# The experts of a mixture layer in plain fp32 on four column groups of TensorE, with 96 places each

## What was changed

CAP is 96. The tokens and the weights are no longer split: XG, the hidden rows and the weights are plain fp32, the weights are read where the transfer put them. An item of the ring is now half the contraction rows of a chunk for gate and up together ("a", "b"), or the down rows ("d"), in two transfers of 1 MB. `columns` makes the product of one block of 128 contraction rows by 1024 weight columns: 96 tokens are three groups of 32, and the outputs go to four groups of 32 PSUM partitions, so that columns 768 to 1023 (for gate and up: the last 256 of the gate) of the three token groups lie in the fourth group of partitions of the two banks. ScalarE and VectorE put them back in place when they read the banks out. The list of slips is read four times, since the gates are also needed on the fourth group of partitions. For more than 96 tokens in an expert there are now 16 passes behind the branch, and 25 instead of 17 blocks of 96 rows are zeroed ahead, three to an item of the stream instead of two.

```diff
-CAP = 128
+CAP = 96
+CG = 32
...
-        HI = hi_lo("w_hi", HT0, NH, HALF)
         LO = [hi_lo(f"w_lo{n}", n * SLOT, SLOT) for n in range(NSLOT)]
-        XG = hi_lo("xg_hl", C0, 2, KT, CAP)
-        AT0 = hi_lo("at0_hl", C0 + 2 * KT * CAP, 2, 4, CAP)
-        mo0 = HT0 + NH * HALF
-        mo = cut(mo0, B0 + 6144)
-        PICK, SG1 = mo(TM, CAP), mo(512)
-        mo(2 * D + T)
+        XG, AT = at(C0, KT, CAP), (at(C0 + KT * P, 4, CAP), at(C0 + KT * P + 4 * P, 4, CAP))
...
-            zeros_after[NAMES.index("d0") + e // 2].append(e)
+            zeros_after[NAMES.index("d0") + e // 3].append(e)
 
...
-        items = [("g", 0), ("u", 0)]
+        items = [("a", 0), ("b", 0)]
         for c in range(1, NC_E):
-            items += [("g", c), ("u", c), ("d", c - 1)]
+            items += [("a", c), ("b", c), ("d", c - 1)]
...
-        FLIP_AT = {2 * items.index(("g", c + 1)): c for c in range(1, NC_E - 1)}
-        FLIP0 = 2 * items.index(("g", 1)) + 1
-        FLIP_AT[FLIP0] = 0
-        FLIP_AT[2 * items.index(("d", NC_E - 2))] = NC_E - 1
-        SC_AT = {4 + 2 * r: (r // TM, r % TM) for r in range(2 * TM)}
-        GT_AT = 2 * items.index(("g", 3))
-        XG_AT = 2 * items.index(("d", NC_E - 2)) + 1
-        LEAD = NH - 1
-        FIRST = NH - 1
-
-        def part_free(eng, n, turn, key):
-
-            if n in ends_bank:
-                kind, c = ends_bank[n]
-                got(eng, (key, "y", 1) if kind == "d" else (key, "gu", c, "gu".index(kind)), turn)
+        FLIP_AT = {items.index(("d", c - 1)): c for c in range(1, NC_E - 1)}
+        FLIP_AT[items.index(("a", 1))] = 0
+        SC_AT = {2 + r: (r // TM, r % TM) for r in range(2 * TM)}
+        GT_AT = items.index(("b", 3))
+        XG_AT = items.index(("d", NC_E - 2))
+
+        def part_free(eng, q, turn, key):
+
+            if q in ends_bank:
+                kind, c = ends_bank[q]
+                got(eng, (key, "y", 1) if kind == "d" else (key, "gu", c, 1), turn)
             else:
-                eng.wait_ge(S("part_used"), turn.count("part_used", sum(r not in ends_bank for r in range(n + 1))))
+                eng.wait_ge(S("part_used"), turn.count("part_used", sum(r not in ends_bank for r in range(q + 1))))
 
...
-                if key == "main_end":
-                    last = mm(p[:, :], lhsT=PICKTR[0:CAP, m * P:(m + 1) * P].bitcast(fp), rhs=YF[0:CAP, n * 512:(n + 1) * 512],
-                              start=True, stop=True)
-                for x in range(0 if key == "main_end" else 2):
-                    last = mm(p[:, :], lhsT=PICKTR[0:CAP, m * P:(m + 1) * P], rhs=YRHL[0:CAP, x, n * 512:(n + 1) * 512],
-                              start=(x == 0), stop=(x == 1))
+                last = mm(p[:, :], lhsT=PICKTR[0:CAP, m * P:(m + 1) * P], rhs=YF[0:CAP, n * 512:(n + 1) * 512],
+                          start=True, stop=True)
                 ready(last, (key, "sc", n, m))
 
+            def columns(wide_, narrow, xs, ws, first, last_):
+
+                for g in range(3):
+                    mm(wide_[CG * g:CG * g + CG, :], lhsT=xs[:, CG * g:CG * g + CG], rhs=ws[0], start=first, stop=last_,
+                       skip_group_check=True)
+                for g in range(2):
+                    a = mm(wide_[96:P, 256 * g:256 * g + 256], lhsT=xs[:, CG * g:CG * g + CG], rhs=ws[2],
+                           start=first and g == 0, stop=last_, skip_group_check=True)
+                for g in range(3):
+                    mm(narrow[CG * g:CG * g + CG, 0:256], lhsT=xs[:, CG * g:CG * g + CG], rhs=ws[1], start=first, stop=last_,
+                       skip_group_check=True)
+                return a, mm(narrow[96:P, 0:256], lhsT=xs[:, 2 * CG:3 * CG], rhs=ws[2], start=first, stop=last_,
+                             skip_group_check=True)
+
             def expert(turn, key):
-                def part(n):
-
-                    pe.wait_ge(S("lo"), turn.count("lo", n + 1))
-                    return w_hi(n), LO[e_slot(n // 2)][:, n % 2 * HALF:(n % 2 + 1) * HALF]
-
                 def flip(c):
 
-                    read_out(pe, (key, "gu", c, 1), turn)
+                    read_out(pe, (key, "gu", c, 0), turn)
                     p = unit(pe, (key, "aT", c), 6, turn)
                     for f in range(4):
                         last = transpose(p[:, f * CAP:(f + 1) * CAP], HID[0:CAP, f * P:(f + 1) * P], CAP)
                     ready(last, (key, "aT", c))
 
                 entry = list(uses)
-                for n in range(NPT):
-                    (kind, c), j = items[n // 2], n % 2
-                    if n < 2:
-                        pe.wait_ge(bank_free[7 - n], turn.value(entry[7 - n], turn.per[7 - n]))
+                for q in range(NI):
+                    kind, c = items[q]
+                    if q < 2:
+                        pe.wait_ge(bank_free[7 - q], turn.value(entry[7 - q], turn.per[7 - q]))
                     if kind == "d":
-                        if j == 0:
-                            read_out(pe, (key, "aT", c), turn)
-                            if c == 0:
-                                acc = [unit(pe, (key, "y", b), 4 + b, turn) for b in range(2)]
-                        hl = part(n)
-                        for f in (2 * j, 2 * j + 1):
-                            for b in range(2):
-                                o = f % 2 * D + b * 512
-                                last = three(acc[b][0:CAP, :], (AT[c % 2][:, 0, f], AT[c % 2][:, 1, f]),
-                                             [w_[:, o:o + 512] for w_ in hl],
-                                             c == 0 and f == 0, c == NC_E - 1 and f == 3)
-                                if c == NC_E - 1 and f == 3:
-                                    ready(last, (key, "y", b))
+                        read_out(pe, (key, "aT", c), turn)
+                        if c == 0:
+                            acc = [unit(pe, (key, "y", b), 4 + b, turn) for b in range(2)]
+                        pe.wait_ge(full[e_slot(q)], turn.weights(e_need(q)))
+                        s = at(e_slot(q) * SLOT, 4, D)
+                        for f in range(4):
+                            end = c == NC_E - 1 and f == 3
+                            wide_, last = columns(acc[0], acc[1], AT[c % 2][:, f],
+                                                  (s[:, f, 0:512], s[:, f, 512:768], s[:, f, 768:D]), c == 0 and f == 0, end)
+                            if end:
+                                ready(wide_, (key, "y", 0))
+                                ready(last, (key, "y", 1))
+                            if q == XG_AT and f == 2:
+                                flip(NC_E - 1)
                     else:
-                        if j == 0:
-                            p = unit(pe, (key, "gu", c, "gu".index(kind)), 2 * (c % 2) + "gu".index(kind), turn)
-                        hl = part(n)
+                        if kind == "a":
+                            ab = [unit(pe, (key, "gu", c, b), 2 * (c % 2) + b, turn) for b in range(2)]
+                        pe.wait_ge(full[e_slot(q)], turn.weights(e_need(q)))
+                        s = at(e_slot(q) * SLOT, 4, D)
                         for a in range(4):
-                            k = 4 * j + a
-                            last = three(p[0:CAP, :], (XG[:, 0, k], XG[:, 1, k]),
-                                         [w_[:, a * 512:(a + 1) * 512] for w_ in hl], k == 0, k == KT - 1)
-                            if n == FLIP0 and a == 1:
-                                flip(0)
-                                p = PS[units[(key, "gu", c, 0)][0]]
-                        if j == 1:
-                            ready(last, (key, "gu", c, "gu".index(kind)))
-                    if n not in ends_bank:
+                            k = a + 4 * (kind == "b")
+                            wide_, last = columns(ab[0], ab[1], XG[:, k], (s[:, a, 512:D], s[:, a, 0:256], s[:, a, 256:512]),
+                                                  k == 0, k == KT - 1)
+                            if k == KT - 1:
+                                ready(wide_, (key, "gu", c, 0))
+                                ready(last, (key, "gu", c, 1))
+                    if q not in ends_bank:
                         last.then_inc(S("part_used"), 1)
 
-                    if key == "over" and n in SC_AT:
-                        scatter(turn, key, turn, *SC_AT[n])
-                    if n in FLIP_AT and n != FLIP0:
-                        flip(FLIP_AT[n])
-                    if n == XG_AT:
+                    if key == "over" and q in SC_AT:
+                        scatter(turn, key, turn, *SC_AT[q])
+                    if q in FLIP_AT:
+                        flip(FLIP_AT[q])
+                    if q == XG_AT:
                         flip_rows(turn, key)
 
...
             def load_expert(e, q):
                 kind, c = items[q]
-                slot = at(e_slot(q) * SLOT, SLOT)
-                if kind == "d":
```

(237 more changed lines are left out.)

18 lines of the change are left out of this document (5 added, 13 removed).

## The program it belongs to

```python
D_MODEL, SEQ, N_EXPERTS, TOP_K, D_FF_EXPERT = 1024, 256, 8, 2, 3584
def moe_swiglu(h, w_router, w_gate, w_up, w_down):
    ...
    logits = (ht @ w_router).astype(jnp.float32)
    top_vals, top_idx = lax.top_k(logits, TOP_K)
    gates = jax.nn.softmax(top_vals, axis=-1)
    flat_e = top_idx.reshape(-1)
    order = jnp.argsort(flat_e)
    tok = order // TOP_K
    xs = ht[tok]
    group_sizes = jnp.bincount(flat_e, length=N_EXPERTS).astype(jnp.int32)
    g = lax.ragged_dot(xs, w_gate, group_sizes)
    u = lax.ragged_dot(xs, w_up, group_sizes)
    y = lax.ragged_dot(jax.nn.silu(g) * u, w_down, group_sizes)
    y = y * gates.reshape(-1)[order][:, None].astype(y.dtype)
    out = jax.ops.segment_sum(y, tok, num_segments=t)
    return out.reshape(bsz, s, d)
```

## Baseline

| | before |
|---|---|
| median of 3 runs | 1416.78 us (1416.54 to 1418.2) |
| span of the profiled execution | 1415.8 us |
| PE busy | 1393.3 us (98%) |
| DVE busy | 1149.6 us (81%) |
| ACT busy | 965.2 us (68%) |
| moved by DMA | 445.97 MB, mean 315 GB/s |
| expert weights | 168 transfers of 2048 KB, 9.2 to 9.3 us from issue to landing |
| chain that ended last | PE 90%, of it 81% of the span on line 442 |

### One profiled run, no edit

How to read it: one execution, slowest core, us unless ns; L and a number is a source line. 1 busy time by engine, 2 the same in 40 slices (tenths; PEclk the granted TensorE clock), 3 DMA queues, 4 the chain that set the end, 5 groups by cost and what they waited for, 6 DMA issues and landing times.

```text
span 1415.8 us, 20009 instructions
## 1 busy us (share of the span) xinstructions
PE 1393.3 (98%) x7562; PEld 1165.3 (82%) x7562; DVE 1149.6 (81%) x1153; ACT 965.2 (68%) x938; POOL 104.5 (7%) x122
## 2 busy tenths in 40 slices
PE   7999999999999999999999999999999999999998
PEld 4687899998868788888888888888888888888886
DVE  6885555555777998998898898899889889889985
ACT  5356544443775877877877787787787778777773
POOL 1743000000200500000000000000000000000110
PEclk9999999999999999999999999999999999999999
DMA  8447799543336899999999999999999999999991
GB/s 237 154 75 290 249 346 349 205 163 126 119 120 238 300 397 393 393 396 397 386 392 388 375 376 394 376 365 396 383 364 392 385 372 377 394 377 365 371 370 57
DMA packets 200900, 445.97 MB, mean 315 GB/s; under 512 B 18482, under 2 KB 27568, under 8 KB 200752
## 3 DMA queue, kind: packets, MB, share of 16 engines
q1 hardware_dynamic: 199008, 440.13, 85.4%
q0 software_dynamic: 1280, 4.20, 1.1%
q10 hardware_dynamic: 560, 0.94, 0.3%
HBM read 421.69 MB, written 21.01 MB: 313 GB/s over the span
## 4 chain that ended last, share of the span: by engine, by line
PE 90%; ACT 2%; ACTq 1%; issue 1%; DVE 0%; DVEq 0%
PE bank L442 81%; PE bank L464 3%; PE bank L721 1%; PE bank L546 1%; ACTq L1045 1%; PE bank L672 1%; PE bank L647 1%; ACT work L1441 0%; ACT w_hi L1606 0%; PE bank L929 0%; PE bank L690 0%; PE bank L950 0%; PE bank L905 0%; PE bank L470 0%; PE bank L699 0%
## 5 line engine op out<-in xcount | busy, mean ns | idle before, releaser
L2096 DVE TENSOR_TENSOR w_lo<-ring,w_hi 128x2048 fp32r<-128x2048 f32 x336 | 764.5, 2290 | 94.0 <-ACT w_hi L1606 92.6
L1606 ACT ACTIVATE w_hi<-ring 128x2048 fp32r<-128x2048 f32 x336 | 640.1, 1918 | 119.4 <-PE bank L442 117.2
L442 PE MATMUL bank<-w_hi,xg_hl 128*128 128x512 f32 x1792 | 557.0, 392 | 0.0
L442 PEld LDWEIGHTS bank<-w_hi,xg_hl 128*128 128x128 f32 x1792 | 332.8, 188 | 67.2
L442 PE MATMUL bank<-w_lo,xg_hl 128*128 128x512 f32 x896 | 349.4, 390 | 0.0
L442 PE MATMUL bank<-w_hi,at_hl 128*128 128x512 f32 x896 | 277.5, 391 | 0.0
L442 PEld LDWEIGHTS bank<-w_lo,xg_hl 128*128 128x128 f32 x896 | 168.1, 188 | 35.7
L442 PEld LDWEIGHTS bank<-w_hi,at_hl 128*128 128x128 f32 x896 | 167.0, 188 | 34.0
L442 PE MATMUL bank<-w_lo,at_hl 128*128 128x512 f32 x448 | 174.5, 390 | 0.0
L1969 DVE TENSOR_TENSOR fpart_hl<-ring,fpart_hl 128x1024 fp32r<-128x1024 f32 x66 | 80.5, 1224 | 75.1 <-ACT fpart_hl L1511 74.9
L442 PE MATMUL bank<-ht_hl,fpart_hl 128*128 128x256 f32 x1056 | 128.0, 283 | 0.0
(11 more groups left out here) (269 smaller groups left out, 1039.6 us busy)
## 6 DMA issues: line engine op xcount, KB each, us to landing
ring<-in_l_moe_w_gate SPq DMA_DIRECT2D x56, 2048.0 KB, 9.3
ring<-in_l_moe_w_up SPq DMA_DIRECT2D x56, 2048.0 KB, 9.2
ring<-in_l_moe_w_down SPq DMA_DIRECT2D x56, 2048.0 KB, 9.2
ring<-in_l_ffn_w_gate SPq DMA_DIRECT2D x5, 2048.0 KB, 13.7
ring<-in_l_ffn_w_up SPq DMA_DIRECT2D x5, 2048.0 KB, 16.6
ring<-in_l_ffn_w_down SPq DMA_DIRECT2D x5, 2048.0 KB, 15.5
buckets<-work SPq DMA_DIRECT2D x17, 512.0 KB, 16.4
results<-work SPq DMA_DIRECT2D x17, 512.0 KB, 12.6
```

Of the source, the lines that this page charges most:

```text
L442: last = mm(p, lhsT=xs[a], rhs=ws[b], start=start and q == 0, stop=stop and q == 2, **kw)
L1606: ac(w_hi(n), at(e_slot(q) * SLOT + j * HALF, HALF), ACT.Copy).then_inc(S("hi"), 1)
L2096: tt(LO[e_slot(q)][:, j * HALF:(j + 1) * HALF], at(e_slot(q) * SLOT + j * HALF, HALF), w_hi(n).bitcast(fp), ALU.subtract).then_inc(S("lo"), 1)
```

## Timing with the edit

New time over old: 1.0117, so slower.

| | before | after |
|---|---|---|
| median | 1416.74 us (1416.54 to 1418.2) | 1433.76 us (1430.48 to 1436.21) |
| ratio | | 1.0117 (95% interval 1.0099 to 1.0134) |
| span of the profiled execution | 1415.8 us | 1428.7 us |
| PE busy | 1393.3 us (98%) | 1370.0 us (96%) |
| DVE, ACT busy | 81%, 68% | 27%, 24% |

What follows compares the result with a forecast made beforehand. TensorE was taken as the bound before, the transfers after: loading from about 461 us takes 860 us, to 1321, plus 5 for the last item, about 5 for scattering and 10 for the tail, 1341; predicted 1342 us, between 1308 and 1382.

Steps and rivals of the forecast that it cites:

- The bound before: Expert stage, from about 460 us on: TensorE busy throughout, with transfers close behind at 380 to 395 GB/s.
- The price of a plain fp32 product: Expert products on TensorE: 0.44 us for 512 columns, so a block takes about 0.67 us instead of 1.36 us.
- Four column groups side by side: Expert products on TensorE: products on 32-wide column groups run four at a time, 768 columns on each group per block.
- TensorE off the path: Expert stage: a ring item takes TensorE 2.7 us instead of 5.4, its transfer 5.2 us, so transfers set the pace.
- the sum: Whole kernel: loads from about 461 to 1321 us, then 5 us last item, about 5 scattering, 10 tail: 1341 us.
- The pace of the transfers: Loads of the expert stage: 338 MB of weights and 6 MB of token rows at 400 GB/s take 860 us.
- three ways to end slower: Whole kernel: overflow passes, fp32 streams not running side by side, or a 1.2 GHz clock; slower had chance 0.15 overall.
- No expert had more than 96 tokens: Strongest rival, expert stage: an expert exceeds 96 tokens, 16 overflow passes at about 108 us each, time near 3070 us.
- Four fp32 streams: Lesser rival, expert products: four streams of 512 columns don't run side by side; item 5.4 us, time near 1415 us.
- A low clock on a half-idle TensorE: Lesser rival, expert stage: TensorE is granted 1.2 GHz, an item takes 5.4 us again, time stays near 1415 us.

## Afterwards

### Why the prediction was wrong

- **The bound before (right).** The prediction held that TensorE's products bounded the expert stage and the transfers were close behind. In the kernel before TensorE was busy for 909 of the 910 us from 460 to 1370 us, and with its products in the changed kernel made nearly four times as quick (operands cut to bf16) the transfers alone still gave 1382.8 us, only 34 us under the 1416.7 us of the kernel before.
- **The price of a plain fp32 product (wrong, the step that failed).** It took a plain fp32 product of 512 columns as 28.4 us / 64 = 0.44 us, and so a block (128 contraction rows by 1024 weight columns, 768 columns on each of four column groups) as 0.67 us. But the 64 were records of the trace, and the code of that line makes 32 products: each plain fp32 product leaves two records. The price is 28.4 / 32 = 0.89 us, and the 96 records of products on narrow column groups were 48 products in the same way. Measured, a block takes 1.29 us where the six fp32r products took 1.36 us, so the work that was to be halved shrank by 5%. 768 columns at four cycles of 2.4 GHz are 1.28 us, and six times 512 columns at one cycle are 1.28 us too. With the operands read as bf16, one record for a product, the same block took 0.345 us. The Trainium skill, "FP8 and Floating Point Precision", section TensorE Precision Notes, has true fp32 as four passes through the array. The traces agree: the block took 1.29 us in fp32 and 0.345 us in bf16, 3.7 times less.
- **Four column groups side by side (right).** The records of three products of 512 columns in three groups run together in 0.60 us (the modelled end included), and 768 columns on each of four groups take 1.29 us; one behind the other they would take four times that.
- **TensorE off the path (wrong, a consequence).** The prediction had TensorE waiting for the transfers. It stayed busy for 1370 of 1428.7 us. What the change took away was the splitting, which VectorE (81% to 27%) and ScalarE (68% to 24%) did beside it, and their idle time is worth nothing here.
- **A cost that was not in the sum: the loop's seams.** The price of the product left little to win; this cost turned it into a loss, and is the main cause of the measured slowdown. A plain fp32 product leaves two records of load and product, and there are nine products for a block instead of six, so a pass over an expert has three times the code of TensorE: 1512 pairs of load and product in the records against 504. Before, the code of one pass was fetched once, and over the seven later passes the queue of instructions was still (32 packets in the whole execution); now it is fetched in every pass (138 packets of 16 KB). After each of seven jumps back to the top of the loop TensorE stood still for 5.0 us, 35.3 us in all, and ran the next 2.5 or 5.9 us of products at 1.2 GHz, which lost about 15 us more. Against it stand 36 us won between the seams. With the passes laid out without a loop the gaps and the low clock vanished, and the changed kernel took 1399.5 us, 1.3% less than before (ratio 0.9871, 0.9854 to 0.9887), where with the loop it takes 1433.8 us; the kernel before, laid out in the same way, stayed the same (0.9995, 0.9986 to 1.0005). That is 34 of the 51 us lost, as 14 us of waits for weights took the place of the gaps. With a third of the bytes in the transfers the gaps shrank to 2.3 us: the code has to come through the DMA engines beside the weights. One packet of code moved within the 5 us of the first gap; what fills the rest of a gap is not shown. The Trainium skill, "Runtime: NRT & Kernel Launch", section Instruction fetch mechanics, gives TensorE a store of 128 KiB, 2048 instructions, filled in blocks of 16 KiB, and says that a taken branch to a target outside the current window of two such blocks forces a fetch before execution goes on. The runs agree with the fetch at the jump and with the size of the store: a pass for which about 14 such packets were fetched (changed kernel) stalled at every jump, and passes of 4 to 7 packets (kernel before, and the bf16 one, with 34 packets in all) were fetched once. They do not agree with a window of two blocks, as these shorter passes are longer than that too, and had no gap.
- **The pace of the transfers (mis-sized).** The sum took 400 GB/s and 860 us. Kept busy all the time, the transfers made 383 GB/s from 460 to 1370 us. Even had the products been as cheap as forecast, 1342 us would not have been reached: with bf16 products, at 0.345 us a block against the forecast's 0.67, the same transfers ended at 1382.8 us. The 400 GB/s lay near the best 10 us of the profile (405 GB/s), which were no measure for a stage of 900 us.
- **The rivals.** The prediction named three ways to end slower. No expert had more than 96 tokens, as no further passes ran. Four fp32 streams did run side by side. A low clock on a half-idle TensorE does come (0.64 of the full clock with bf16 operands), but in the changed kernel TensorE was not half-idle. The time ended 19 us above the 1415 us named for the last two, and for neither of their reasons.

### What to carry to other kernels

Check the count of a group in the profile against the count in the code before dividing a busy time by it: here a factor of two in one division made a change that leaves TensorE's time nearly as it was look like one that halves it. Before a loop's body on TensorE grows, ask whether its code is still fetched only once; the packets on the instruction queue tell it, and a body that no longer fits cost a stall at each turn here, longer with the DMA engines full, and some microseconds at the low clock after it. Where an engine is to be taken off the path, price the next bound by its average over a long stretch, not by its best window.

### What the runs showed of the hardware

- A plain fp32 product on TensorE leaves two records and, at 2.4 GHz, takes 0.86 us for 512 columns on 32-wide column groups, and 28.4 / 32 = 0.89 us on the whole array; four groups run side by side, as a block took 1.29 us.
- A loop of 4 to 7 packets of code was fetched once (no packet on TensorE's queue over seven turns of the kernel before); one of about 14 was fetched in every turn and cost, at the jump, 5.0 us of idleness with the DMA share at 1.04 and 2.3 us at 0.40. Inside a pass the fetches cost nothing that the trace shows: with the passes laid out, 125 packets came in and TensorE had no gap for code.
- After 5.0 us of idleness the granted clock was 1.2 GHz at all seven seams; after the gaps of 2.3 us it was at three of seven.
